# A hybrid decoder layer on eight cores: GLA as one chain of single slots beside the projections, halo units beside the last GLA, ScalarE's side steps behind the first exponential

## The chip, the cores and the metric

One Trainium2 chip, one program on all 8 of its cores, each with its own part of the batch. The metric is the device time in microseconds (us) of the slowest core. A core has TensorE (matmul), VectorE, ScalarE, GpSimd (POOL) and SyncE (SP, which here only issues DMAs), each with its own queue in order, and semaphores between them.

## What is computed

```python
D_MODEL, BATCH, SEQ, D_FF = 1024, 4, 4096, 2816
def hybrid_mixer(h, ...):
    proj = h @ w_in        # q, k, v of 8 x 64 attention heads; q, k (4 x 64), v (4 x 128), gate rank 16, r of GLA
    o_sb = stick_breaking_attention(...)   # w = exp(log_sigmoid(z) + sum over later keys of log_sigmoid(-z)), strictly causal
    log_a = log_sigmoid(g_lr @ gla_w_gate + gla_b_gate) / 16
    o_gla = gla_chunked(...)               # S_t = diag(a_t) S_(t-1) + k_t^T v_t, o_t = q_t S_t
    o = concat(head_rms_norm(o_sb) * g1, head_rms_norm(o_gla) * g2 * silu(g_r))
    return o @ w_out
def reference(x, c, ...):
    shift_a, scale_a, gate_a, shift_f, scale_f, gate_f = split(silu(c) @ w_ada + b_ada)
    x = layer_norm(ALPHA * x + (1 + gate_a) * hybrid_mixer(x * (1 + scale_a) + shift_a))
    h = x * (1 + scale_f) + shift_f
    y = (silu(causal_conv3(h @ w_ff_gate) + conv_b) * (h @ w_ff_up)) @ w_down
    return layer_norm(ALPHA * x + (1 + gate_f) * y)
```

## The kernel before

**Work and tiles.** A core writes 2048 rows of the output in four tiles t of 512 query rows (four blocks j of 128) and reads 4096 rows of its sequence as keys, 1024 new ones a tile. Attention is cut into 320 units of (tile t, head pair hp, key block kb): `UNITS`. Tile t has 4 x (8t + 8) units, so tile 1 starts at unit 32, tile 2 at 96, tile 3 at 192. In a unit TensorE makes scores (`z`), ScalarE takes Exp into ES and Ln into SP, TensorE adds the running sum of SP to the scores (`neg`), ScalarE takes Exp into WT, TensorE multiplies by V (`av`), and VectorE scales and adds into OACC. TensorE's iteration n is z(n+2), av(n), neg(n+1); z(n+2) waits for WT(n). ScalarE's iteration n is ES(n+1), WT(n), SP(n+1). Units of diagonal key blocks cover fewer of the 512 queries.

**Side steps.** Everything else is a list of steps laid between the iterations by `make_plan`. A step has a share on each engine, and every engine walks the same list `PL.items`. The steps are: `cv` (x in transposed form, scaled to HT and HTO: half of each on VectorE and half on POOL, with x loaded by SP), `fm` and `tm` (projections, 8 matmuls of 128x512 each, called a job below; weights are loaded by POOL into three FMW buffers and one TMW), `sr`/`srm` (silu of r: three instructions of ScalarE and a product, with r's result kept in its PSUM bank), `g1` to `g14` (one pair p of 128-row blocks of GLA; 16 pairs, state S2), `pr`/`mg` (modulation vectors, and w_out and w_down scaled on POOL and stored to DRAM), `hz he hn hw hv` (16 halo units: attention for the 32 rows ahead of the core's blocks, which the causal convolution needs), `hF` to `hX` (the halo's norm, output projection and layer norm), `dT dO dS dR dN dX` (D of tile t: mixer output, residual, layer norm, transposition), `hG eG eU eA eM` (E: gate and up, 22 chunks), `fD fU fS fR fN fW` (F: down projection in groups of PSUM banks, residual, layer norm, store). In the names of steps, S is the statistics on VectorE, R the root on ScalarE, N the scaling on VectorE and the gain and bias on POOL, W the store by SP.

**Order.** The planner adds credit at RATE for each unit and takes groups of steps while their weights fit, at most CAP groups a unit; `need` forces a projection five units before its use. GLA of tile t runs beside the attention projections of tile t+1, as groups that hold a back step of pair p and a front step of pair p+1, up to three steps or more a unit. The plan in numbers: the first projections of GLA end at unit 13, the last GLA step is at unit 153, then comes the step `sw` (SP drains its stores, loads LN gains, halo rows; POOL loads HMB), the halo and D0 take units 154 to 191, E0 192 to 232, F0 233 to 252, D1 252 to 264, E1 264 to 302, F1 302 to 321. D, E and F of tiles 2 and 3 come behind the last unit (the tail).

**Banks.** Of eight PSUM banks attention holds six. Side steps have banks 6 and 7 in turn (`bank_free` waits until the last user of a bank has been read); only in the tail do they have all eight.

**Lines.** All of TensorE's products go through `mm` (L756) and `more` (L760), ScalarE's through `act` (L1176), VectorE's through `vts`, `vtt`, `vstt`, `vcopy` (L1361, L1364, L1367, L1370), POOL's through `ptt` (L1878). ARENA is the SBUF region that all side buffers share.

Of the kernel before, what the change touches and what calls it, by code (L numbers as in the profile page):

```python
# [11 lines left out]
P = 128  # L12
# [22 lines left out]
RATE = {"p0": 2.0, "p": 1.5, "h": 1.2, "e": 1.15}  # L35
CAP = {"p0": 3, "p": 2, "h": 2, "e": 3}
# [24 lines left out]
FM_NAMES = ["Q0", "Q1", "Q2", "Q3", "K0", "K1", "K2", "K3", "LR", "GK0", "GK1", "GQ0", "GQ1"]  # L61
# [24 lines left out]
NXT = 4  # L86


class Plan:


    def __init__(self):
        self.items = []
        self.bank, self.cnt = {}, {}
        self.used = [0] * 8
        self.pos = {}
        self.rot = 0
        self.allowed = list(range(8))
        self.cum = 0.0

    def add(self, step, weight=0.0, jobs=(), banks=None):
        for key in jobs:
            if banks is None:
                b = self.allowed[self.rot % len(self.allowed)]
                self.rot += 1
            else:
                b = banks[jobs.index(key)]
            self.bank[key] = b
            self.cnt[key] = self.used[b]
            self.used[b] += 1  # L110
        self.cum += weight
        self.pos[step] = len(self.items)
        self.items.append(("S", step))
# [5 lines left out]
def gla_front(p):  # L119
    return [("g1", p), ("g2", p), ("g3", p), ("g4", p), ("g5", p)]  # L120


def gla_back(p):
    return [("g6", p), ("g7", p), ("g8", p), ("g9", p), ("g10", p), ("g11", p), ("g12", p), ("g13", p), ("g14", p)]


GLA_JOBS = {"g1": ("u",), "g3": ("cb", "qb"), "g6": ("tr",), "g7": ("a0", "a1"), "g8": ("b0", "b1"), "g9": ("o",),
            "g10": ("oh",), "g11": ("kv",)}
GLA_W = {"g1": 0.55, "g3": 1.0, "g6": 0.15, "g7": 0.35, "g8": 0.35, "g9": 0.45, "g10": 0.45, "g11": 0.3}


def step_jobs(s):
# [10 lines left out]
STEP_W = {"fm": 1.0, "tm": 1.0, "hfm": 0.25, "hr": 1.0, "dT": 0.3, "dO": 1.0, "dX": 0.6, "eG": 1.0, "eU": 1.0, "fD": 0.5,  # L143
# [3 lines left out]
def step_weight(s):  # L147
    if s[0] in GLA_W:
        return GLA_W[s[0]]
    return STEP_W.get(s[0], 0.0)  # L150

# [5 lines left out]
def macro_attn(t):  # L157

    out = []
    for n in ("Q0", "Q1", "Q2", "Q3"):  # L160
        out.append(("fm", t, n, 0))
        if t == 0:
            out.append(("hfm", n))
    out += [("fm", t, f"K{h}", hf) for h in range(4) for hf in range(2)]
    out += [("tm", t, "V", j) for j in range(8)]
# [3 lines left out]
def macro_lin(t):  # L169

    out = [("fm", t, n, hf) for n in ("LR", "GK0") for hf in range(2)]
    out += [("tm", t, "GV", j) for j in range(8)]
    out += [("fm", t, "GK1", hf) for hf in range(2)]
# [22 lines left out]
def macro_gla(t):  # L196

    slots = []
    fr = [gla_front(4 * t + i) for i in range(4)] + [[]]
    bk = [[]] + [gla_back(4 * t + i) for i in range(4)]  # L200
    for r in range(5):
        a, b = fr[r], bk[r]
        n = max(len(a), len(b))
        for i in range(n):
            g = []
            if i < len(b):
                g.append(b[i])
            if i < len(a):
                g.append(a[i])
            slots.append(g)  # L210
    return slots
# [12 lines left out]
def e_steps(t):  # L224
    out = []
    for i in range(NFC + 2):
        if 0 <= i - 2 < NFC:
            out.append(("eU", t, i - 2))
            out.append(("eM", t, i - 2))
# [9 lines left out]
def halo_and_first_out():  # L239

    ds = [s for s in d_steps(0) if s[0] != "dX"]
    out = []
    for u in range(16):
        front = [("hv", u - 1)] if u > 0 else []
        out += [front + [("hz", u), ("he", u)], [ds.pop(0)] if ds and u > 1 else [],
                [("hn", u), ("hw", u)], [ds.pop(0)] if ds and u > 1 else []]
    out += [[("hv", 15)], [("hF",)], [("hR",)], [("hM",)], [("hQ",)]]
    out += [[s] for s in ds]
    out += [[("hT",)], [("hO", 0)], [("hO", 1)], [("hS",)], [("hRR",)], [("hN",)], [("hX",)]]
    out += [[("dX", 0, kc)] for kc in range(8)]  # L250
    return [g for g in out if g]
# [3 lines left out]
               [[(0, 0), (0, 1), (1, 0), (1, 1)], [(2, 0), (2, 1), (3, 0), (3, 1)]]) for t in range(4)}  # L255
# [5 lines left out]

def make_plan():
    pl = Plan()
    prep = [("pr", q) for q in range(NPREP)]
# [6 lines left out]
    for s in conversions(0) + [("cvh",)] + macro_attn(0):  # L271
        pl.add(s, step_weight(s), step_jobs(s))


    stream = []
    groups_p = [[s] for s in macro_lin(0)]
    for t in range(1, 4):
        cvs, hv, gl = conversions(t), macro_attn(t), macro_gla(t - 1)
        beside = [[] for _ in gl]
# [2087 lines left out]
```

## Time and profile before

| | |
|---|---|
| median of two runs | 2308.45 us (2306.0 and 2310.89) |
| the profiled execution | 2307.2 us |
| its slowest core, span | 2305.6 us (the others 2282.1 to 2305.1) |
| TensorE busy | 1558.7 us, 68% |
| VectorE busy | 1355.1 us, 59% |
| ScalarE busy | 1080.7 us, 47% |
| POOL busy | 686.8 us, 30% |
| mean granted TensorE clock, core 0 | 0.833 of 2.4 GHz |
| DMA | 242.78 MB, mean 105 GB/s |

Busy times are sums over one execution on one core. The clock is the mean of what TensorE was granted, 1.0 for 2.4 GHz and 0.5 for 1.2. In rows of a timeline the brackets give the engine's idle time before the instruction and what released it.

### The profile page before, as it was taken

The page shows a single profiled execution, that of the slowest core. Times are in us where ns is not written, and L with a number is a line of the kernel's source. Part 1 is how long each engine was busy: PE and PEld are TensorE (multiplying, and loading weights), DVE is VectorE, ACT ScalarE, POOL GpSimd, SP SyncE. Part 2 cuts the span into 40 slices and gives each one's busy share as a digit, 9 for nine tenths or more (in the row PEclk, how much of TensorE's full clock was granted, in tenths as well). Part 3 has the DMA queues.
Part 4 walks back from the last instruction along what each step waited for, and adds up shares of the span by engine and source line. Part 5 has one row for each costly group of instructions (what it writes and reads, how often), then busy time and mean ns, then how long its engine had stood idle before and what let it go on. Part 6 is the DMA issues. An engine that isn't in the chain of part 4 may idle for free.

```text
span 2305.6 us, 34892 instructions; the slowest of 8 cores (2282.1 to 2305.6 us)
## 1 busy us (share of the span) xinstructions
PE 1558.7 (68%) x9320; PEld 734.2 (32%) x9320; DVE 1355.1 (59%) x2644; ACT 1080.7 (47%) x1557; POOL 686.8 (30%) x535
## 2 busy tenths in 40 slices
PE   1594769677867785545545777866688865964884
PEld 1232333333333333322222333322333323421431
DVE  4344666567667664533455887538678546814752
ACT  0043336535655474444554786744689611500330
POOL 1256537644423431000021222013221024324323
PEclk9996879778968896656666898887799987998998
DMA  8645434532554251040002566352122453454344
GB/s 215 150 92 151 118 82 102 148 89 55 131 135 103 55 135 39 10 135 10 3 1 38 126 123 135 99 173 76 42 74 81 119 174 99 142 168 169 113 146 153
DMA packets 134689, 242.78 MB, mean 105 GB/s; under 512 B 26131, under 2 KB 36164, under 8 KB 132454
## 3 DMA queue, kind: packets, MB, share of 16 engines
q1 hardware_dynamic: 115222, 203.45, 28.6%
q0 software_dynamic: 19280, 37.10, 10.6%
q8 instruction: 85, 1.39, 0.3%
q14 instruction: 102, 0.84, 0.1%
HBM read 245.45 MB, written 32.15 MB: 120 GB/s over the span
## 4 chain that ended last, share of the span: by engine, by line
PE 38%; DVE 26%; issue 14%; DMA 9%; ACT 7%; POOL 3%; SPq 2%; DVEq 1%; ACTq 0%; POOLq 0%
PE PP L756 32%; DVE ARENA L1367 5%; DVE OACC L1364 5%; DVE ARENA L1364 5%; PE PP L760 5%; DVE ARENA L1361 5%; DMA ARENA<-wd_s 4%; POOL ARENA L1878 3%; ACT ES L1176 2%; ACT WT L1176 2%; ACT ARENA L1176 2%; DMA VA<-w_ada 1%; DMA ARENA<-xt 1%; DVE ARENA L1370 1%; ACT SP L1176 1%
## 5 line engine op out<-in xcount | busy, mean ns | idle before, releaser
L756 PE MATMUL PP<-ARENA 128*128 128x512 bf16 (+5 forms) x4408 | 1012.5, 383 | 244.0 <-DMA ARENA<-wd_s 61.9
L1878 POOL TENSOR_TENSOR ARENA<-ARENA 128x512 f32<-128x512 f32 (+3 forms) x286 | 441.8, 1547 | 1089.8 <-DVE ARENA L1361 567.2
L756 PEld LDWEIGHTS PP<-ARENA 128*128 128x128 bf16 (+2 forms) x4408 | 421.4, 104 | 802.3 <-issue 459.4
L1176 ACT ACTIVATE ES<-PP 128x1024 f32<-128x1024 f32 (+3 forms) x320 | 285.0, 891 | 377.5 <-PE PP L760 258.3
L1176 ACT ACTIVATE WT<-PP 128x1024 bf16<-128x1024 f32 (+3 forms) x320 | 285.3, 892 | 29.6 <-PE PP L760 28.9
L1176 ACT ACTIVATE SP<-ES 128x1024 bf16<-128x1024 f32 (+3 forms) x320 | 296.8, 928 | 0.6 <-issue 0.3
L756 PE MATMUL PP<-QT,KT 64*128 64x512 bf16 (+3 forms) x640 | 135.5, 403 | 230.2 <-ACT WT L1176 229.6
L1176 ACT ACTIVATE ARENA<-ARENA 128x512 f32<-128x512 f32 (+1 forms) x330 | 207.6, 629 | 159.7 <-DVE ARENA L1364 135.9
L1361 DVE TENSOR_SCALAR FA<-PP 128x8 f32<-128x8 f32 (+3 forms) x304 | 49.4, 162 | 333.9 <-PE PP L756 330.5
L1364 DVE TENSOR_TENSOR OACC<-OACC,FA 128x512 f32<-128x512 f32 (+3 forms) x304 | 224.2, 738 | 32.5 <-DVE FA L1361 1.1
L760 PE MATMUL PP<-SP,CBF 128*128 128x512 bf16 (+3 forms) x640 | 206.0, 409 | 7.1 <-ACT SP L1176 6.0
L1364 DVE TENSOR_TENSOR OACC<-OACC,PP 128x512 f32<-128x512 f32 (+3 forms) x304 | 183.4, 603 | 32.0 <-DVE OACC L1364 0.5
L756 PE MATMUL PP<-VA,WT 128*128 128x65 bf16 x2176 | 137.3, 208 | 76.1 <-DVE OACC L1364 74.9
L1176 ACT ACTIVATE ARENA<-PP 128x512 f32<-128x512 f32 (+4 forms) x129 | 56.6, 464 | 259.3 <-PE PP L756 154.0
L756 PEld LDWEIGHTS PP<-QT,KT 64*128 64x128 bf16 x640 | 35.6, 95 | 353.3 <-issue 349.4
L756 PEld LDWEIGHTS PP<-VA,WT 128*128 128x128 bf16 x2176 | 103.7, 107 | 137.5 <-issue 137.3
L1367 DVE SCALAR_TENSOR_TENSOR ARENA<-PP,SMALL,ARENA 128x508 f32<-128x508 f32 (+1 forms) x176 | 131.0, 744 | 19.5 <-DVE ARENA L1367 0.9
L1367 DVE SCALAR_TENSOR_TENSOR ARENA<-ARENA,PP 128x512 f32<-128x512 f32 (+1 forms) x66 | 43.5, 683 | 150.8 <-PE PP L756 139.4
L1176 ACT ACTIVATE DST<-DST 128x1 f32<-128x1 f32 x64 | 13.0, 203 | 238.5 <-DVE DST L1641 235.5
L756 PE MATMUL PP<-CF,ARENA 128*128 128x128 f32 (+2 forms) x320 | 62.8, 363 | 62.7 <-DVE ARENA L1367 47.8
L1939 POOL TENSOR_SCALAR ARENA<-ARENA,CACT 128x512 f32<-128x512 f32 x56 | 95.4, 1703 | 24.4 <-DMA ARENA<-w_ada 23.5
L1370 DVE COPY ARENA<-PP 128x512 f32<-128x512 f32 (+6 forms) x120 | 66.3, 552 | 52.1 <-PE PP L756 43.0
(99 smaller groups left out, 1235.1 us busy)
## 6 DMA issues: line engine op xcount, KB each, us to landing
ARENA<-wd_s SPq DMA_DIRECT2D x176, 256.0 KB, 3.1
ARENA<-xt SPq DMA_DIRECT2D x96, 256.0 KB, 3.8
ARENA<-wg_s SPq DMA_DIRECT2D x66, 256.0 KB, 2.7
ARENA<-wu_s SPq DMA_DIRECT2D x66, 256.0 KB, 2.7
ARENA<-w_ada SPq DMA_DIRECT2D x64, 256.0 KB, 3.3
ARENA<-wfm POOLq DMA_DIRECT2D x48, 256.0 KB, 4.5
ARENA<-wtm POOLq DMA_DIRECT2D x12, 1024.0 KB, 10.0
ARENA<-w_down SPq DMA_DIRECT2D x44, 256.0 KB, 3.4
```

Of the source, the lines that this page charges most:

```text
L756: return e.matmul(out, lhsT=lhsT, rhs=rhs, start=start, stop=stop)
L760: return e.matmul(out, lhsT=lhsT, rhs=rhs, start=False, stop=True, skip_group_check=True)
L1176: return e.activation(out=out, in_=in_, func=func, bias=bias, scale=scale)
L1361: return e.tensor_scalar(out=out, in0=in0, scalar1=s1, scalar2=s2, op0=op0, op1=op1)
L1364: return e.tensor_tensor(out=out, in0=in0, in1=in1, op=op)
L1367: return e.scalar_tensor_tensor(out=out, in0=in0, scalar=scalar, in1=in1, op0=op0, op1=op1)
L1370: return e.tensor_copy(out=out, in_=in_)
L1878: return e.tensor_tensor(out=out, in0=in0, in1=in1, op=op)
L1939: e.tensor_scalar(out=st, in0=st, scalar1=CACT[:, b:b + 1], scalar2=None, op0=ALU.mult, op1=ALU.bypass).then_inc(pp, 1)
```

## The change

The planner is written anew. (1) Ahead of unit 0 stand only Q0, K0 and V (11 full jobs, where 20 stood); the order of weights alternates Q and K. (2) GLA is one list of 120 slots for all 16 pairs, seven slots a pair, one slot a unit; `g3`, `g4` and `g5` are split into a K side and a Q side (`q3`, `q4`, `q5`), and waits go to the half that is needed. (3) `gates` says for a step which steps must stand in an earlier unit. Projections fill up to three jobs a unit at a credit of 2.1, then 2.0. (4) A step takes the least recently used free bank, and one that is held (r, halo scores) is passed over. (5) Halo units start three units behind the last `srm`, one half a unit, beside GLA; HMB's load becomes the step `hL`. The switch comes behind both. (6) ScalarE does the side steps of a unit behind the first Exp of the next (`scalar_order`). (7) TK has six buffers in place of four, SL and CT three in place of two, `eU`/`eM` follow `eG` by three chunks in place of two, F of tiles 2 and 3 is one group of eight banks in place of two of four (22 weight loads in place of 44), and layer norms of a group take all statistics, then all roots.

```diff
-RATE = {"p0": 2.0, "p": 1.5, "h": 1.2, "e": 1.15}
-CAP = {"p0": 3, "p": 2, "h": 2, "e": 3}
+RATE = {"p0": 2.1, "p": 2.0, "h": 1.2, "e": 1.15}
+CAP = {"h": 2, "e": 3}
...
+GLA_BACK = ((("g6",), 0), (("g7",), 1), (("g8",), 2), (("g9",), 3), (("g10", "g11"), 4), (("g12",), 5), (("g13",), 6), (("g14",), 7))
+GLA_FRONT = ((("g1", "g2"), 0), (("g3", "g4"), 1), (("q3", "q4"), 2), (("g5",), 3), (("q5",), 6))
+ROUND = 7
+
+
+def gla_slots():
+
+    slots = [[] for _ in range(ROUND * 17 + 1)]
+    for p in range(16):
+        for steps, at in GLA_BACK:
+            slots[ROUND * (p + 1) + at] += [(k, p) for k in steps]
+    for p in range(16):
+        for steps, at in GLA_FRONT:
+            slots[ROUND * p + at] += [(k, p) for k in steps]
+    return [g for g in slots if g]
...
+def gates(s):
+
+    k = s[0]
+    if k == "g1":
+        return [("fm", s[1] // 4, "LR", (s[1] % 4) // 2)]
+    if k == "g3":
+        return [("hr",)] if s[1] == 0 else []
+    if k == "g5":
+        return [("fm", s[1] // 4, f"GK{g}", (s[1] % 4) // 2) for g in range(2)]
+    if k == "q5":
+        return [("fm", s[1] // 4, f"GQ{g}", 0) for g in range(2)] + ([("hfm", f"GQ{g}") for g in range(2)] if s[1] == 0 else [])
+    if k == "g9":
+        return [("tm", s[1] // 4, "GV", 2 * (s[1] % 4) + x) for x in range(2)] + ([("hsrm",)] if s[1] == 0 else [])
+    if k == "g14":
+        return [("srm", s[1])]
+    if k == "cv" and s[1] >= 3:
+        t, r = divmod(s[1], 3)
+        if r == 0:
+            return [("srm", 4 * t - 1)] + ([("hsrm",)] if t == 1 else [])
+        return [("tm", t - 1, "GV", 7)]
+    if k == "fm":
+        t, n = s[1], s[2]
+        if n[0] in "QK" and t > 0:
+            return [("cv", 3 * t + (0 if n[0] == "Q" else 1 + s[3]), 3)]
+        if n == "LR" and t > 0:
+            return [("g2", 4 * t - 1)]
+        if n[0] == "G" and t > 0:
+            return [("q5", 4 * t - 1)]
+    if k == "tm" and s[1] > 0:
+        t, n, j = s[1], s[2], s[3]
+        if n == "V":
+            return [("cv", 3 * t + 1 + j // 4, 3)]
+        if n == "GV":
+            return [("g11", 4 * (t - 1) + j // 2)]
+        return [("g14", 4 * (t - 1) + j)]
+    return []
...
+    for i in range(NFC + 3):
+        if 0 <= i - 3 < NFC:
+            out.append(("eU", t, i - 3))
+            out.append(("eM", t, i - 3))
...
+        out += [([("hv", u - 1)] if u > 0 else []) + [("hz", u), ("he", u)], [("hn", u), ("hw", u)]]
+    return out + [[("hv", 15)]]
...
-               [[(0, 0), (0, 1), (1, 0), (1, 1)], [(2, 0), (2, 1), (3, 0), (3, 1)]]) for t in range(4)}
+               [[(j, hf) for j in range(4) for hf in range(2)]]) for t in range(4)}
...
+        acc = min(acc, 2.0) + RATE["p0" if n < U_FIRST[1] else "p"]
+
+        if r_open and gap_of[r_open[0]] < n:
+            emit(r_open[1], n)
+            r_open = None
...
+        if hl_at is not None and n >= hl_at + 3 and halo:
+            for s in halo.pop(0):
+                emit(s, n)
+                acc -= step_weight(s)
+        if slots and all(open_gate(s, n) for s in slots[0]):
+            for s in slots.pop(0):
+                emit(s, n)
+                acc -= step_weight(s)
+        if mg_at and mg_at[0] <= n:
+            emit(mg_at[1], n)
+            acc -= step_weight(mg_at[1])
+            mg_at = None
+        for _ in range(2 if n < U_FIRST[1] else 1):
+            if conv and open_gate(conv[0], n):
+                emit(conv.pop(0), n)
+        jobs = 0
+        while heavy:
+            s = heavy[0]
+            late = s in need and need[s] - 4 <= n
+            if (acc < 0.5 or jobs == 3) and not late:
+                break
+            if s[0] == "fm" and s[2][0] == "Q" and s[1] >= 2 and n < U_FIRST[s[1] - 1]:
+                break
+            if not open_gate(s, n):
+                break
+            if (s[0] == "hr" or (s[0] == "tm" and s[2] == "R")) and r_open:
+                break
+            if s[0] == "tm" and s[2] == "R" and n < gap_of[("tm", s[1], "GV", 7)] + 4:
+                break
+            emit(heavy.pop(0), n)
+            jobs += 1
+            acc -= step_weight(s)
+            if s[0] == "tm" and s[2] == "R":
+                i = 4 * s[1] + s[3]
+                emit(("sr", i), n)
+                r_open = (("sr", i), ("srm", i))
+            elif s[0] == "hr":
+                emit(("hsr",), n)
+                r_open = (("hsr",), ("hsrm",))
+        if qi < NPREP and mg_at is None:
+            emit(("pr", qi), n)
...
+    stream = [[("sw",), ("dL", 0)] + [("dK", 0, j) for j in range(4)]]
+    stream += halo_end_and_first_out()
+    at_e = len(stream)
...
+def scalar_order():
+
+    out, late, seen = [], [], False
+    for pos, (kind, arg) in enumerate(PL.items):
+        if pos == PL.tail_at:
+            out += late
+            late, seen = [], False
+        if kind == "I":
+            out += [("E", arg)] + late + [("I", arg)]
+            late, seen = [], True
+        elif seen:
+            late.append((kind, arg))
+        else:
+            out.append((kind, arg))
...
-        def iteration(n):
+        def first_exp(n):
             if 0 <= n + 1 < NU:
                 u = n + 1
                 N = UNITS[u].N
@@ -1191,6 +1272,8 @@
                 if u > 0:
                     e.wait_ge(sm["c_l"], u)
                 act(ES[:, :, 0:N], ZZ[u % 2][:, :, 0:N], AF.Exp).then_inc(sm["c_e"], 1)
+
+        def iteration(n):
             if 0 <= n < NU:
...
```

## Rows read from the trace of the kernel before

**Rows 1.** The page's first line, of the slowest core.

```profile
span 2305.6 us, 34892 instructions; the slowest of 8 cores (2282.1 to 2305.6 us)
```

**Rows 2.** Stages: length, PE, PEld, DVE, ACT, POOL busy, clock, DMA share, GB/s.

```profile
188.00:337.00 149.00, 91.48 (x557) 48.48 (x558) 91.04 (x197) 46.90 (x92) 74.73 (x63) 0.76 0.48 117
337.00:409.00 72.00, 60.16 (x383) 27.39 (x380) 43.21 (x84) 45.05 (x63) 49.57 (x38) 0.89 0.41 96
409.00:603.00 194.00, 146.58 (x873) 77.47 (x874) 128.30 (x266) 90.10 (x136) 97.23 (x77) 0.81 0.40 101
...
874.00:1004.00 130.00, 72.30 (x468) 44.72 (x468) 71.97 (x177) 64.19 (x98) 9.49 (x8) 0.62 0.04 12
...
1065.00:1262.00 197.00, 103.67 (x854) 51.59 (x855) 93.00 (x196) 98.23 (x148) 26.60 (x16) 0.65 0.05 8
1262.00:1462.00 200.00, 148.14 (x1022) 65.04 (x1020) 157.07 (x374) 150.51 (x194) 48.08 (x60) 0.90 0.55 119
```

**Rows 3.** The same stages, ScalarE's instructions that touch ES: busy, count, clock.

```profile
188.00:337.00 149.00, 27.31 (x39) 0.76 0.48 117
337.00:409.00 72.00, 28.27 (x33) 0.89 0.41 96
409.00:603.00 194.00, 56.23 (x64) 0.81 0.40 101
...
874.00:1004.00 130.00, 38.77 (x43) 0.62 0.04 12
...
1065.00:1262.00 197.00, 55.72 (x64) 0.65 0.05 8
1262.00:1462.00 200.00, 79.53 (x83) 0.90 0.55 119
```

**Rows 4.** Waits from 188 to 1262 us: in total, how often, the longest.

```profile
PE PP L756 <- ACT WT L1176: 189.1, 72, 10.6
...
ACT ARENA L1176 <- PE PP L756: 153.5, 48, 27.1
ACT GST L1176 <- DVE GST L1361: 116.4, 16, 12.4
...
ACT ARENA L1176 <- PE PP L760: 105.2, 32, 14.5
```

**Rows 5.** Timeline, the end of the start: start, us, engine, line, what.

```profile
83.36 0.67 DVE L1361 TENSOR_SCALAR QT<-PP 128x512 bf16<-128x512 f32 x1
...
109.01 0.69 DVE L1370 CAST VA<-PP 128x512 bf16<-128x512 f32 x1 [1.03 <-PE PP L756]
...
121.09 0.69 DVE L1370 CAST VA<-PP 128x512 bf16<-128x512 f32 x1 [1.03 <-PE PP L756]
...
121.62 1.02 ACT L1176 ACTIVATE ES<-PP 128x1024 f32<-128x1024 f32 x1 [112.36 <-PE PP L760]
```

**Rows 6.** Timeline, one unit with a halo unit's steps.

```profile
1030.30 1.01 ACT L1176 ACTIVATE ES<-PP 128x1024 f32<-128x1024 f32 x1
1031.21 1.02 ACT L1176 ACTIVATE WT<-PP 128x1024 bf16<-128x1024 f32 x1
...
1032.37 0.61 PE L756 MATMUL PP<-QT,KT 64*128 64x512 bf16 x2 [3.50 <-ACT WT L1176]
```

**Rows 7.** The tail: stages F2 and D3, a wait, four instructions of norms.

```profile
2016.00:2085.60 69.60, 44.16 (x176) 16.49 (x176) 12.70 (x23) 4.54 (x10) 12.44 (x6) 0.95 0.61 182
2085.60:2145.00 59.40, 26.06 (x128) 14.33 (x128) 33.33 (x53) 2.43 (x12) 28.36 (x12) 0.77 0.32 114
...
PE PP L756 <- DMA ARENA<-wd_s: 49.6, 39, 4.9
...
2120.97 0.81 DVE L1361 TENSOR_SCALAR ARENA<-ARENA,DST 128x1024 f32<-128x1024 f32 x1
2127.53 2.80 DVE L1361 TENSOR_SCALAR ARENA<-ARENA,DST 128x1024 f32<-128x1024 f32 x1
...
2291.07 10.16 POOL L1878 TENSOR_TENSOR ARENA<-ARENA 128x1024 f32<-128x1024 f32 x4 [21.38 <-DVE ARENA L1361]
```

More of the change, by code:

```diff
@@ L96, in __init__, with free_banks, add @@
         self.pos = {}
-        self.rot = 0
         self.allowed = list(range(8))
[L99 to L107, printed above, removed]
+        self.last = [-1] * 8
+        self.held = {}
+    def free_banks(self):
+        return [b for b in self.allowed if b not in self.held.values()]
+    def add(self, step):
+        for key in step_jobs(step):
+            b = min(self.free_banks(), key=lambda x: self.last[x])
+            self.last[b] = sum(self.used)
             self.bank[key] = b
@@ L236, in e_steps, with halo_units @@
     return out
-def halo_and_first_out():
-    ds = [s for s in d_steps(0) if s[0] != "dX"]
+def halo_units():
     out = []
     for u in range(16):
[L244 to L251, printed above, removed]
+        out += [([("hv", u - 1)] if u > 0 else []) + [("hz", u), ("he", u)], [("hn", u), ("hw", u)]]
+    return out + [[("hv", 15)]]
@@ L262, in make_plan, with with_norm @@
+def with_norm(groups, norm, t):
+    out = []
+    late = t == 3
+    for i, g in enumerate(groups):
+        out.append((norm.pop(0) if norm else []) + g)
+        if late and ("fW", t - 1, 1) in out[-1]:
+            out.append([("dK", t, 2), ("dK", t, 3)])
+            late = False
+    return out + [g for g in norm if g]
 def make_plan():
     pl = Plan()
-    prep = [("pr", q) for q in range(NPREP)]
     after = {}
@@ L330, in with_norm @@
-    def with_norm(groups, norm, t):
-        out = []
-        for i, g in enumerate(groups):
-            out.append(norm.pop(0) + g if norm else g)
-            if not norm and i >= 6 and ("dK", t, 2) not in sum(out, []):
-                out.append([("dK", t, 2), ("dK", t, 3)])
-        return out
+    first = macro_attn(0)
+    for s in conversions(0) + [("cvh",)] + first[:12]:
+        pl.add(s)
+    heavy = first[12:] + macro_lin(0)
+    conv = []
+    for t in range(1, 4):
+        conv += conversions(t)
+        heavy += macro_attn(t) + macro_lin(t)
@@ new lines, in make_plan, with emit, open_gate @@
+    slots = gla_slots()
+    halo = halo_units()
+    gap_of = {}
+    need = {}
+    for n_, u in enumerate(UNITS):
+        if u.kb >= 8 * u.t:
+            need.setdefault(("fm", u.t, f"K{u.hp}", (u.kb - 8 * u.t) // 4), n_)
+            need.setdefault(("tm", u.t, "V", u.kb - 8 * u.t), n_)
+        need.setdefault(("fm", u.t, f"Q{u.hp}", 0), n_)
+    def emit(s, n):
+        pl.add(s)
+        gap_of[s] = n
+    def open_gate(s, n):
+        return all(x in gap_of and gap_of[x] < n for x in gates(s))
@@ L643, in build_program @@
     TMW = cv.take([P, 8, 512], BF16)
+    HT_AT = cv.off
     HT = cv.take([P, 8, 1024], BF16)
```

407 lines of the change are left out of this document (180 added, 227 removed), and 4 rows, old and new, of the table sem_names.

## The prediction

> **What bounds the kernel now.** I read the page first [rows 1], then the stages, cut where the plan changes its work [rows 2], the instructions on ES in the same stages [rows 3], the waits of the middle stretch [rows 4], and three close-ups: the start [rows 5], one halo unit [rows 6] and the tail [rows 7].
>
> Two instructions touch ES in each attention unit (the first Exp writes it, the Ln reads it), so half the count in [rows 3] is the number of units. That gives a pace: 149 us for 19.5 units is 7.6 us, then 4.4 (337 to 409), 6.1 (409 to 603), 6.0 (874 to 1004), 6.2 (1065 to 1262) and 4.8 (1262 to 1462). ScalarE alone would need 2.75: its three attention instructions start 0.91 us apart [rows 6]. The reader is to see that the slow stages are not full. Beside projections alone TensorE is busy 60.2 of 72 us at clock 0.89; where GLA runs it is 91.5 of 149, 72.3 of 130, and in the halo 103.7 of 197, at clock 0.76, 0.62 and 0.65 [rows 2]. So no engine bounds units 14 to 191: a handoff does. From 188 to 1262 us ScalarE waits 116.4 us in 16 waits for the GLA's mean squares (GST), 153.5 and 105.2 us for TensorE's side steps, and TensorE 189.1 us for the second Exp [rows 4]. [Rows 6] shows how: ScalarE's queue has the side step, then ES, then WT; TensorE's next unit waits 3.50 us for WT, though WT's own input was ready before the side step. Each side step thus stops both engines in turn. From 1262 on TensorE is busy 148 of 200 us at clock 0.90, ScalarE 151 and VectorE 157: little is to be had there.
>
> **The change part by part.**
>
> *Start.* TensorE does 11 full jobs before unit 0 in place of 20. Jobs there are evicted every (121.09 - 109.01)/7 = 1.73 us, and Q0 is evicted at 83.4 [rows 5]. After it come K0 twice and V eight times, 17.3 us, and a small one: attention starts at about 103 in place of 121.6. That is -19 us; the nine jobs are paid beside units, below. K0's and V's weights are among those loaded first.
>
> *Where the steps fall.* By hand through the new rules (credit 2.1 a unit below unit 32, then 2.0; a job costs 1, a GLA period of 7 units 3.6; no step before its gate): the first projections are done at unit 19. GLA slots run at one a unit from 20, stall 2 at 53, 6 to 10 around each of 77 and 115, 3 around 90 and 129, and end near 160. Attention's projections for the next tile wait for 12 conversions at one a unit (62 to 73, 100 to 111). The halo goes from 140 to 172. The switch is at 173, D0 has 16 units (two groups each, weight 16.5 at 1.2), so E0 starts at 189, where it started at 192. Almost nothing moves into or out of the window: the gain must come from the pace.
>
> *The pace.* (a) 20 units with 27 jobs and five R jobs: 4.4, the pace of [rows 3] for jobs alone; attention's early units are short ones but jobs are more: 88. (b) 93 units with about 1.2 jobs and a single GLA slot. Their TensorE work is some 1.4 + 1.2 x 1.8 + 0.9 = 4.4 us (a job is 1.73 and its handoff; attention and slot are my estimate of what the stages' busy times leave beside their jobs), and the best mixed stages keep it 75% busy [rows 2]; with WT no longer behind ES I take 83%, so 5.35: 498. (c) 24 units with a slot and a conversion: 2.75 and about 1.6 for a slot, since four slots of seven hold a step of ScalarE's: 106. (d) 23 units of slot and halo half-unit. A halo unit now costs two periods of about 12.5 us together (6.2 each, [rows 3]); ES leaves both cycles, 0.91 each, so 5.45 a period, and a slot adds 1.2: 152. (e) 13 periods of halo alone: 71. (f) D0 in 16 units with the halo's end: the switch now loads weights, gains and rows just before D0 needs them, some 15 us uncovered: 110. Together 1025 us, E0 at 103 + 3 + 1025 = 1131, before 1262. ScalarE's GST waits fall inside this sum; where they went, nothing else is late, because g12 is one slot ahead of g13 and its DVE work has a whole unit. Bounds: if (b) keeps 6.1, the pace of 409 to 603, it costs 70 more; if it gets 4.4, 88 less.
>
> *Moved past queues.* In ScalarE's queue each side step moves behind the next ES and stays ahead of WT. ES needs only its own scores, so nothing waits on a late one. HMB's load moves out of the switch, on POOL, behind two waits for projections long done. Conversions no longer come three to a unit, so SP's x loads and POOL's weight loads meet shorter waits. Against that, R's result holds one of the two side banks from its unit to the next, and a halo's scores do so always: then each GLA job waits for the eviction before it. I cost this at the 1.2 of (d), and bound it by 0 and by 1.7 a job (0.69 of eviction and the 1.03 of VectorE's gap in [rows 5]).
>
> *E, F, D in the window.* Three SL and CT buffers, statistics of two tiles before their roots, all four row loads of the next tile ahead: 1262 to 1866 is 604 us; I take 20 off, between 0 and 50.
>
> *Tail, 440 us.* F2 and F3 need 22 weight loads in place of 44. F2 took 69.6 us, TensorE 44.2 busy [rows 7], 49.6 us of waits on wd_s in the whole tail. A chunk is now 16 matmuls, 3.5 us, against a load of about 4 us asked for two chunks ahead: 11 chunks of 3.8, 42 us, so -22 for each of the two (with the stage's ends left as they are). But norms no longer run under the second half. At the end two tiles cost POOL 10.2 us after the last matmul; now four cost 20.3, and eight evictions and four statistics stand ahead (3 and 3 us more): +15. In D3 POOL has eight tiles of about 5 us where it had six (28.4 busy of 59.4 us): +6. D2 keeps six tiles and has its rows loaded: -10. Sum -22 - 22 + 15 + 6 - 10 = -33, so 407.
>
> One row speaks against packing VectorE and POOL closer. VectorE's 128x1024 scaling takes 0.81 us by itself and 2.80 while POOL works [rows 7]. The Trainium skill (Advanced Engine Details and Errata, Mode Summary) says that GpSimd and VectorE's two-port instructions block each other. By that rule, which the two rows bear out, the tail's norms would lose up to 2 us a tile, if they were on VectorE's path. Four tiles wait for POOL's 5 us each anyway, so the sum leaves it out.
>
> **Sum.** 1131 + 584 + 407 = 2122 us of span against 2305.6. The profiled run took 2307.2, the median is 2308.45: so about 2124.
>
> **Rivals.**
> 1. *The handoffs stay.* Stage (b) keeps 6.1 us, the held bank serialises (d) to 8.2: +70 +37, 2230. For it: one PSUM bank for up to three jobs. Against: the waits that rows show are ScalarE's, not TensorE's for banks.
> 2. *TensorE's clock follows.* Fuller stages showed clock 0.89 and 0.90 [rows 2]. If (b) runs at the pace of 337 to 409, -88: 2035.
> 3. *Slower.* Every job in (a) and (b), 151 of them, waits for the eviction of the one before, 1.7 us each: +257, 2380. Place: bank_free on TensorE with VectorE's copy as its releaser. It decides from 1.5 us a job. For it: both allowed banks are in use and q5 alone puts six VectorE instructions ahead of copies. Against: two banks carried two jobs a unit at 4.4.
> 4. *It does not do what it says.* The steps are spread but wait for the same chain, since GLA's recurrence and the gates set the pace: E0 no earlier but for the start's 19 us, which nine jobs take back, and half of the tail's 33: 2290.
> 5. *Ports.* VectorE's scalings and conversions stretch beside POOL by 2 us on some 15 tiles on the path: +30, 2155. This is the rule above, at its worst.
>
> **How the numbers follow.** Forecast 0.50, with its own range 2060 to 2190; handoffs stay 0.20; clock 0.10; slower 0.06; does nothing 0.07; ports 0.07. The range 2030 to 2245 leaves out the slower and the idle case and a little on either side. Two per cent, about what can be told from no change, is 46 us: faster is below 2262. Faster has forecast, handoffs (most), clock and ports: 0.85. Same 0.08, slower 0.07.
>
> **What would show it.** Attention's first Exp near 103; GST waits below 30 us in place of 116.4; the wait of TensorE for WT below half of 189; E0 near 1130; clock above 0.75 between 190 and 870; F2 and F3 at 42 us; a last stretch of 35 us without TensorE. I would be wrong if TensorE waits for VectorE's evictions in the GLA stages, if E0's first work is later than 1200, or if the switch leaves a hole of over 30 us.

## The result and the profile after

| | before | after |
|---|---|---|
| median | 2312.84 us (30 runs) | 2321.54 us (31 runs) |
| ratio, 95% interval | | 1.0046, 1.0028 to 1.0064 |
| span of the slowest core | 2305.6 us | 2311.6 us (core 4) |
| TensorE / VectorE / ScalarE / POOL busy | 1558.7 / 1355.1 / 1080.7 / 686.8 us | 1551.7 / 1365.5 / 1090.2 / 681.8 us |
| first unit's WT | 124.8 us | 106.2 us |
| E0's first work | 1262 us, unit 192 | 1264.8 us, unit 188 |
| WT of the last unit | 1865.7 us | 1898.6 us |
| from there to the end | 440 us | 413 us |

The ratios leave out runs in which a die had a lower clock (for one version below, e15, that leaves a single time), while the medians are of all runs. The forecast was 2124 us. The kernel takes 0.5 per cent longer than before, within what counts as the same. The last rows of the table say where: 19 us gained at the start are gone again by E0, 131 units take the place of 127 behind it, and the tail gives 27 back.

The stages after, in the columns of [rows 2], and under them ScalarE's instructions on ES, as in [rows 3]:

```profile
span 2311.6 us, 34614 instructions; the slowest of 8 cores (2295.9 to 2311.6 us)
```

```profile
170.00:289.00 119.00, 78.82 (x434) 38.35 (x438) 62.90 (x134) 51.38 (x92) 67.91 (x56) 0.75 0.56 134
289.00:603.00 314.00, 216.04 (x1262) 113.11 (x1283) 186.50 (x385) 139.83 (x209) 150.16 (x120) 0.77 0.36 89
603.00:971.00 368.00, 259.60 (x1492) 126.44 (x1520) 217.01 (x422) 180.81 (x248) 110.24 (x99) 0.80 0.38 93
971.00:1081.00 110.00, 65.44 (x521) 38.01 (x526) 55.17 (x147) 62.40 (x95) 2.24 (x2) 0.59 0.02 6
...
1265.00:1490.00 225.00, 162.80 (x1065) 70.90 (x1085) 161.11 (x385) 156.78 (x205) 48.65 (x60) 0.89 0.51 112
1899.00:2312.00 413.00, 283.58 (x1271) 130.54 (x1295) 242.92 (x368) 90.32 (x168) 142.52 (x80) 0.86 0.36 111
```

```profile
289.00:603.00 314.00, 84.38 (x96) 0.77 0.36 89
603.00:971.00 368.00, 107.97 (x114) 0.80 0.38 93
```

From 289 to 603 us 48 units take 6.5 us each, from 603 to 971 us 57 take 6.5. The stages are even now, as the plan wants, but none is as fast as 337 to 409 was [rows 3], and TensorE is busy 69 and 71% of them, less than the 76% of 409 to 603 before. The waits from 170 to 1265 us, columns as in [rows 4]:

```profile
ACT ARENA L1257 <- PE PP L835: 206.5, 63, 6.6
PE PP L835 <- ACT WT L1257: 174.3, 85, 4.6
ACT ES L1257 <- PE PP L835: 150.3, 50, 19.8
...
ACT ES L1257 <- PE PP L839: 123.5, 71, 14.6
...
PE PP L835 <- DVE ARENA L1455: 58.7, 42, 4.8
PE PP L835 <- DVE ARENA L1461: 51.3, 28, 4.8
...
ACT GST L1257 <- DVE GST L1452: 6.4, 4, 2.3
```

The GST waits (116.4 us in [rows 4]) are down to 6.4 us. But TensorE still waits 174 us for WT, and oftener (85 times, 72 before), and ScalarE 206 us for side steps. TensorE also waits 110 us for VectorE, nearly all of it up to the end of an instruction that empties a side bank. One unit's timeline, the slot of g7 and g3 with g4, shows the cycle:

```profile
735.99 1.02 ACT L1257 ACTIVATE ES<-PP 128x1024 f32<-128x1024 f32 x1
...
736.91 0.64 PE L835 MATMUL PP<-ARENA 128*128 128x260 bf16 x2
...
738.12 0.76 DVE L1455 TENSOR_TENSOR ARENA<-PP,CF 128x260 bf16<-128x260 f32 x2
738.65 1.78 PEld L835 LDWEIGHTS PP<-CF,ARENA 128*128 128x128 f32 x8 [1.59 <-issue]
738.68 2.04 PE L835 MATMUL PP<-CF,ARENA 128*128 128x128 f32 x8 [1.13 <-DVE ARENA L1455]
...
740.88 0.66 ACT L1257 ACTIVATE ARENA<-PP 128x256 f32<-128x256 f32 x2 [3.87 <-PE PP L835]
741.42 1.03 ACT L1257 ACTIVATE WT<-PP 128x1024 bf16<-128x1024 f32 x1
...
742.60 0.61 PE L835 MATMUL PP<-QT,KT 64*128 64x512 bf16 x2 [1.87 <-ACT WT L1257]
```

ES ends at 737.0. Then ScalarE's queue has g4, which waits 3.87 us for g3's matmuls. These take 2.04 us, and before that they wait 1.13 us for VectorE to empty one of the two side banks, as g7 has filled both. WT stands behind g4, and the next unit's scores wait for WT. Moving the side step behind ES took ES out of this cycle; WT and both engines stayed in it.

### The profile page after: what moved, and what is told of

It reads as the page before. It is cut to its first block, busy times and chain, and to the rows that moved or that the text cites. A ratio compares the mean times of both kernels' runs of the same rounds, so it can differ in the third digit from the quotient of the medians.

```text
span 2311.6 us, 34614 instructions; the slowest of 8 cores (2295.9 to 2311.6 us)
## 1 busy us (share of the span) xinstructions
PE 1551.7 (67%) x9159; PEld 740.6 (32%) x9320; DVE 1365.5 (59%) x2644; ACT 1090.2 (47%) x1557; POOL 681.8 (29%) x535
## 4 chain that ended last, share of the span: by engine, by line
PE 38%; DVE 24%; issue 16%; ACT 10%; DMA 7%; POOL 3%; DVEq 1%; SPq 1%; ACTq 1%; POOLq 0%
PE PP L835 32%; DVE OACC L1455 5%; DVE ARENA L1458 5%; DVE ARENA L1455 4%; PE PP L839 4%; ACT WT L1257 4%; DVE ARENA L1452 4%; ACT ARENA L1257 4%; POOL ARENA L1975 3%; DMA ARENA<-wd_s 2%; ACT SP L1257 2%; DVE ARENA L1461 1%; DMA ARENA<-xt 1%; DVE DST L1733 1%; DMA KT<-w_ada 1%
## 5 line engine op out<-in xcount | busy, mean ns | idle before, releaser
L835 PE MATMUL PP<-ARENA 128*128 128x512 bf16 (+3 forms) x4316 | 997.4, 384 | 248.0 <-DVE ARENA L1461 84.3
L1455 DVE TENSOR_TENSOR OACC<-OACC,FA 128x512 f32<-128x512 f32 (+3 forms) x304 | 237.2, 780 | 32.7 <-DVE FA L1452 1.5
L839 PE MATMUL PP<-SP,CBF 128*128 128x512 bf16 (+3 forms) x571 | 186.4, 403 | 22.7 <-ACT SP L1257 13.8
L835 PE MATMUL PP<-CF,ARENA 128*128 128x128 f32 (+2 forms) x320 | 69.9, 379 | 92.0 <-DVE ARENA L1458 47.9
```

The lines of the kernel that those rows point to most:

```text
L835: return e.matmul(out, lhsT=lhsT, rhs=rhs, start=start, stop=stop)
L839: return e.matmul(out, lhsT=lhsT, rhs=rhs, start=False, stop=True, skip_group_check=True)
L1455: return e.tensor_tensor(out=out, in0=in0, in1=in1, op=op)
```

## The experiments

Each was timed beside the kernel before. Units are counted by the starts of WT, but for the table of experiment 9.

**1. Where ScalarE's side steps stand.** Four places in its queue, nothing else changed. `late` is the list of side steps of a unit:

```diff
-            out += [("E", arg)] + late + [("I", arg)]
+            out += late + [("E", arg), ("I", arg)]               # e1_old_order
+            out += [("E", arg), ("W", arg)] + late + [("I", arg)]  # e7_between: W is WT, I only SP
+            out += [("E", arg), ("I", arg)] + late               # e2_behind_ln
```

> The changed kernel with ScalarE's side steps back ahead of the first Exp (the order of the kernel before). Theory A (ScalarE's queue: a side step still stands ahead of the second Exp, and TensorE's next unit waits for that one; putting it behind the first Exp saves at most that Exp, 0.9 us, where the wait is long enough): some 110 of units 13 to 170 hold such a step, half of the 0.9 us is seen, and E gets back the 25 us it lost: 20 to 60 us slower than the changed kernel in the first part, 25 faster in E0, so 2315 to 2360. Theory B (TensorE's own chain of two banks and half clock sets the unit, ScalarE is idle anyway): no difference before unit 188, so 2295 to 2320.

> The changed kernel with ScalarE's side steps one instruction later: behind the second Exp (WT), still ahead of the Ln (SP). If what costs is that TensorE's next unit waits for WT behind a side step, nearly all of the 2320 to 2192 is had here already: 2190 to 2230. If what costs is that the whole chain of the next unit (SP, its matmul, WT) starts late, this gains about half or less: 2250 to 2300. If only the order against ES counted, nothing: 2320.

> The changed kernel with ScalarE's side steps of a unit behind all three attention instructions of the next unit (first Exp, second Exp, Ln). Theory A: the second Exp no longer stands behind a step that waits for TensorE, the 206 us in which side steps wait for TensorE between 170 and 1265 us go for the most part, and the GLA slots with g3 and q3 fall from about 7.4 us a unit to 5 to 6: 2150 to 2230. Theory B (banks and TensorE): the same chain neg, g7, eviction, g3 remains on TensorE, so the time stays within 20 us of 2321; the side step that comes later even frees its bank later, +10.

| side steps stand | median | ratio, 95% interval |
|---|---|---|
| ahead of ES (e1_old_order) | 2361.96 us | 1.0219, 1.0185 to 1.0252 |
| behind ES (the changed kernel) | 2321.54 us | 1.0046, 1.0028 to 1.0064 |
| behind WT (e7_between) | 2251.70 us | 0.9762, 0.9735 to 0.9789 |
| behind SP (e2_behind_ln) | 2192.04 us | 0.9479, 0.9420 to 0.9538 |

Each place further back is worth 40 to 70 us. The first row (2 us above the range expected for it) also says that the change without its new order in ScalarE's queue would cost 2.2%. With the steps between WT and SP the wait for WT falls to 36.2 us and another appears, that of the mask's sums (L839) for SP:

```profile
PE PP L839 <- ACT SP L1257: 83.0, 64, 2.9
...
PE PP L835 <- ACT WT L1257: 36.2, 36, 1.7
```

All three activations of a unit lie in one cycle with TensorE, so a side step costs wherever it parts them. Behind SP (172 to 1158 us of that run) the list reads:

```profile
ACT ARENA L1257 <- PE PP L835: 97.8, 49, 4.9
...
PE PP L835 <- DVE ARENA L1455: 72.2, 43, 4.4
PE PP L835 <- DVE ARENA L1461: 62.4, 32, 4.7
...
PE PP L835 <- ACT WT L1257: 52.3, 46, 3.1
```

TensorE's wait for WT is down from 174 to 52 us, and its largest cause of waiting is now VectorE's evictions (135 us, 110 in the changed kernel).

Shorter waits are not all of the gain. The stretch from WT of unit 20 to WT of unit 137, in the changed kernel, in e2 and in e14 (experiment 9), on the slowest core of each and in the columns of [rows 2]:

```profile
216.00:971.00 755.00, 526.72 (x3040) 266.29 (x3094) 451.48 (x905) 348.44 (x509) 305.53 (x256) 0.78 0.40 97
...
199.00:901.00 702.00, 510.79 (x3096) 251.04 (x3094) 464.86 (x908) 347.77 (x512) 310.54 (x259) 0.82 0.43 106
...
198.00:857.00 659.00, 483.55 (x3100) 235.88 (x3098) 450.06 (x916) 345.22 (x514) 311.62 (x260) 0.86 0.46 113
```

TensorE's work in these units is nearly the same (56 matmul records are missing in the first row), but the granted clock is 0.78, 0.82 and 0.86, and its busy time falls with it, from 527 to 511 and 484 us. On the mean of the eight cores it is busy 537, 503 and 484 us and idle 217, 190 and 169. So of the 61 us from the first to the second 27 are less idle time, and of the 40 from the second to the third 21; the rest is the same work done at a higher clock.

**2. The same order on the old plan.** 138 of the old plan's 159 side-step entries go behind SP; the other 21 are read by TensorE in their own unit or free a bank that it needs there.

```diff
-        for kind, arg in PL.items:
+        for kind, arg in scalar_order():   # late steps behind E and I, but those of held_back()
```

> The kernel before with its own plan; only ScalarE's queue is changed: 138 of its 159 side-step entries beside attention go behind ES, WT and SP of the next unit (the other 21 are read by TensorE in the same unit, or free a bank that it needs there). If ScalarE's order is what costs, whatever the plan: in the changed kernel the same move was worth 2362 to 2192, 7.2 per cent; here, with one in eight left, 4 to 6 per cent of 2308: 2170 to 2215. If the order is only worth much beside single slots, as a whole unit passes between a step and its reader there, while here readers in the next unit come late: 2260 to 2308.

2235.82 us, ratio 0.9661 (0.9626 to 0.9695), between the two ranges expected. The order in one queue brings 3.4% without the plan. With the new plan it is 5.2%: the plan, start and tail included, is worth some 44 us beside it, and cost some 50 without it (e1 against before). The waits of this run, 183 to 1157 us:

```profile
ACT ARENA L1242 <- PE PP L822: 109.3, 29, 27.9
...
PE PP L822 <- ACT WT L1242: 52.1, 45, 3.2
...
ACT GST L1242 <- DVE GST L1432: 43.8, 11, 9.3
```

**3. Fewer, fuller slots.** Four slots a pair in place of seven, on the changed kernel.

```diff
-GLA_BACK = ((("g6",), 0), (("g7",), 1), (("g8",), 2), (("g9",), 3), (("g10", "g11"), 4), (("g12",), 5), ...
+GLA_BACK = ((("g6", "g7"), 0), (("g8", "g9"), 1), (("g10", "g11", "g12"), 2), (("g13",), 3), (("g14",), 4))
-GLA_FRONT = ((("g1", "g2"), 0), (("g3", "g4"), 1), (("q3", "q4"), 2), (("g5",), 3), (("q5",), 6))
-ROUND = 7
+GLA_FRONT = ((("g1", "g2"), 0), (("g3", "g4", "q3", "q4"), 1), (("g5",), 2), (("q5",), 3))
+ROUND = 4
```

> The changed kernel with four slots a pair of GLA in place of seven (g6 g7 | g8 g9 | g10 g11 g12 | g13, and g1 g2 | g3 g4 q3 q4 | g5 | q5), so two units of four hold a wait of ScalarE for TensorE's fp32 products, where three of seven did. Theory A (each stopped unit costs, few stops are better): 16 x about 4 us less, 2250 to 2290. Theory B (each GLA job waits for the eviction of the one before, more of them in a unit only make that unit longer): 2310 to 2360. Theory C, the reason for the change (a step whose input comes from the unit before costs nothing): slower, since g8 and g9, g10 and g12 now wait inside a unit: 2340 or more.

2333.77 us, 1.0097 (1.0063 to 1.0131). Stopping ScalarE in fewer units does not pay here. A slot now fills up to five banks (g8, g9, g3 and q3) with two to be had, and those units take TensorE 10.8 us (5.1 without a slot); that the banks are the reason was not tested by itself.

**4. The switch.** The gains' loads go last, and the attention rows' go first, ahead of w_out's 2 MB.

```diff
-            for dst, src in ((LN1G, ln1_g), (LN1B, ln1_b), (LN2G, ln2_g), (LN2B, ln2_b)):   # in switch()
+                if arg == ("dK", 0, 3):                                                     # behind the rows
+                    for dst, src in ((LN1G, ln1_g), (LN1B, ln1_b), (LN2G, ln2_g), (LN2B, ln2_b)):
...
```

> The changed kernel with the four broadcast loads of layer norm gains (2 MB) issued behind the rows and weights of D0, and the first two on_s tiles ahead of the 2 MB of w_out. At unit 172 TensorE waits 20.2 us for on_s with attention behind it. If it is the order of the loads, 8 to 12 us of that hole go: 2309 to 2314. If it is the switch itself or the loads' volume, nothing changes.

2319.65 us, 1.0028 (1.0009 to 1.0048): some 2 us, too little to be told from nothing. The wait itself does hang on the order of the loads. It is one wait in the changed kernel, and two smaller ones in e6 (1150 to 1270 us):

```profile
1185.21 1.01 PE L1053 MATMUL PP<-CBF,ARENA 128*128 128x128 bf16 x8 [20.17 <-DMA ARENA<-on_s]
...
PE PP L1053 <- DMA ARENA<-on_s: 6.5, 1, 6.5
PE PP L835 <- DMA ARENA<-wout_s: 5.5, 1, 5.5
```

Unit 172 falls from 23.2 to 9.6 us, unit 173 grows from 5.4 to 11.7 as it now waits for w_out, and from the switch to E0 the kernel wins 5 us of 103.

**5. Is VectorE's order the next bound?** On e2: inside a unit the evictions of projections go ahead of VectorE's conversions and of g5, q5, g12, g14.

```diff
-        for kind, arg in PL.items:
+        for kind, arg in vector_order():   # settle(): cv, and g5, q5, g12, g14 if no g step follows, last
```

> The variant with ScalarE's side steps behind the Ln (2192), and on VectorE, inside each unit, the steps that free no PSUM bank (conversions, and g5, q5, g12, g14 where no later GLA step of the unit follows) behind the projections' evictions. In the trace of that variant TensorE waits 60 us for VectorE's copies out of side banks and 72 us for L1455 between 200 and 1055 us, once 4.7 us for one copy behind three scalings and a conversion. If VectorE's queue has become the bound of the middle stages: 20 to 70 us less, 2120 to 2170. If the other waits take it back, as they did in the change itself: 2180 to 2200. If the delayed steps come late for their own readers: above 2200.

2209.78 us, 0.9573 (0.9549 to 0.9597), some 20 us worse than e2. This order does not help. That the delayed steps came late for their own readers, as expected for a time above 2200, was not followed in the trace.

**6. Loads in pieces.** In the changed kernel two units, 245 and 315, take 18.2 and 18.3 us. The first:

```profile
1539.70 2.15 SPq L2223 DMA_DIRECT2D ARENA<-xq  x4
...
1541.94 17.76 SPq L2251 DMA_DIRECT2D ARENA<-wd_s  x5
...
1557.45 1.86 PE L835 MATMUL PP<-ARENA 128*128 128x512 bf16 x4 [12.84 <-DMA ARENA<-wd_s]
```

The change puts WOUT's 2 MB and four row loads of 0.5 MB of the next tile just ahead of F's own weight loads. On e2, WOUT goes in eight pieces, and the four row loads are spread over chunks as well:

```diff
+            if t < 3 and gi == (2 if t < 2 else 0) and 0 < c < 9:
+                out[-1].append(("dW", t + 1, c - 1))     # WOUT[:, kc, :], one eighth
+            if t < 2 and gi == 3 and c in (1, 3, 5, 7):
+                out[-1].append(("dK", t + 1, c // 2))
...
```

> The variant at 2192 with the 2 MB load of WOUT for the next tile cut into eight loads, one to each of eight fD chunks, and the four row loads spread as well; the attention rows' load by itself. If the holes of 15 us at units 245 and 315 are the weight loads of fD queued behind these 4 MB, both go and 20 to 30 us with them: 2162 to 2172, windows without holes there. If the loads are needed in that time anyway and DMA is the bound, the holes break into smaller ones and the time stays: 2185 to 2195.

2176.48 us, 0.9415 (0.9380 to 0.9450), 16 us less than e2, where 20 to 30 were expected. Units 233 to 252 fall from 4.74 to 4.33 us each and units 302 to 319 from 4.82 to 4.19: (0.41 x 19) + (0.63 x 17) = 18.5 us. The Trainium skill (Perfetto Trace Analysis, DMA Optimizations) says that splitting DMAs may let the work finish sooner if the engines are generally idle; this run agrees, with 16 us; in e2 the DMA share from E0 to the last unit (1158 to 1771 us) is 0.43.

**7. F's groups.** On e2 one part of the change is undone, and the next tile's loads move with the groups.

```diff
-               [[(j, hf) for j in range(4) for hf in range(2)]]) for t in range(4)}
+               [[(0, 0), (0, 1), (1, 0), (1, 1)], [(2, 0), (2, 1), (3, 0), (3, 1)]]) for t in range(4)}
...
```

> The variant at 2192 with one part of the change undone: F2 and F3 in two groups of four banks, as before, in place of one of eight. By my sum eight banks bring 22 us for each of F2 and F3 and cost 15 at the end and 6 in D3: undone, about 23 us more, 2215. If the halved weight loads are given back at the end, where four tiles' norms stand alone: 2185 to 2200.

2185.08 us, 0.9468 (0.9448 to 0.9487): no worse than e2 with 2192.04. The tail is 413 us long with one group of eight and with two of four. The version of 6 with the old groups:

> The version meant to be best: the changed kernel with side steps behind the Ln, WOUT and rows in pieces (2176), and F2 and F3 in two groups of four as before (7 us less than one of eight in the last runs). If the two add: 2165 to 2175. If the groups of four only seemed faster: 2176 to 2182.

2172.89 us, 0.9406 (0.9363 to 0.9449), which overlaps 6: no difference is shown.

**8. The slots' own matmuls.** On 6, the matmuls of g1, g3 and q3 are done in bf16 on constants in place of fp32 on the decays, so this kernel leaves the true decays out.

```diff
-                               LL[:, x * 256 + g * 128:x * 256 + (g + 1) * 128], TRIS if x else SUPS, True, True)
+                               IDB, NEGU, True, True)
...
```

> The version at 2176 with the matmuls of g1, g3 and q3 in bf16 on constants in place of fp32 on the decays, same shapes and waits; the true decays are left out of the output. In the traces one pair's g1 takes 2.07 us and g3 2.04 to 4.04 at half clock. My forecast priced a slot at 1.2 to 1.6 us, without the longer matmuls of g1 to g3. If TensorE's own time in the slots is what the middle stages are short of, 16 pairs give 4 to 6 us each: 2080 to 2112. If these matmuls lie in TensorE's waits for VectorE and ScalarE: 2150 to 2176.

2150.23 us, 0.9306 (0.9255 to 0.9357): 26 us, or 1.6 a pair, less than g1 alone takes. These fp32 products are the smaller part of a slot's price. The clock takes some of the gain back: from unit 20 to 137 it is 0.80 here and 0.82 in 6.

**9. No third bank in a slot.** Units grouped by what they hold, 20 to 137 (23 in the last row only), mean us of one, from TensorE's product with V in one unit to that in the next. This stretch holds TensorE's side steps of the unit. (From WT to WT, a unit of e12 and e14 holds TensorE's side steps of the unit before, as neg and WT come ahead of them. The expectations of e14 and e16 count so, and their figures for g7 and g8 belong in part to the slots before.)

| unit holds | changed kernel | e12 | e14 |
|---|---|---|---|
| no slot, 1.9 jobs | 5.05 | 4.97 | 4.65 |
| g7 with g3, g4 / g7 alone | 8.32 | 7.67 | 7.64 |
| g8 with q3, q4 / g8 alone | 8.60 | 7.00 | 5.29 |
| g10, g11 | 8.57 | 7.85 | 6.53 |
| g12 / g12 with g3, g4, q3, q4 | 4.20 | 4.36 | 6.61 |
| g6, g14 with g1, g2 / with q5 | 8.83 | 7.93 | 4.34 |
| all 118 units | 6.46 | 5.95 | 5.63 |

The slots with g7 and g3 fill three banks, and so do those with g8 and q3. With a job beside them a fourth. In e12 the timeline shows a third fill also for g6, g1 and a projection:

```profile
727.15 1.72 DVE L1462 SCALAR_TENSOR_TENSOR ARENA<-ARENA,GST 128x128 bf16<-128x128 f32 x4
728.79 0.47 DVE L1456 TENSOR_SCALAR ARENA<-S,ARENA 128x128 bf16<-128x128 f32 x2
729.18 0.41 DVE L1465 COPY ARENA<-PP 128x512 bf16<-128x512 bf16 x1
...
729.74 3.17 PE L839 MATMUL PP<-ARENA 128*128 128x512 bf16 x8 [4.44 <-DVE ARENA L1465]
```

TensorE stands 4.44 us, for a copy of 0.41 that is queued behind VectorE's attention steps and g14. The Trainium skill (Perfetto Trace Analysis, Matmuls) has independent groups rotate through PSUM banks so that one is emptied beside the next; with two banks a third fill in a unit has nothing to rotate to. The edit spreads the fills:

```diff
-GLA_FRONT = ((("g1", "g2"), 0), (("g3", "g4"), 1), (("q3", "q4"), 2), (("g5",), 3), (("q5",), 6))
+GLA_FRONT = ((("g1", "g2"), 3), (("g3", "g4", "q3", "q4"), 5), (("g5",), 6), (("q5",), 7))   # e14, e16
+GLA_FRONT = ((("g1", "g2"), 3), (("g3", "g4"), 5), (("q3", "q4", "g5"), 6), (("q5",), 7))    # e15
```

e14 and e15 make it on e12, e16 on the changed kernel.

> The best version so far (side steps behind the Ln, loads in pieces, groups of four; 2173) with the GLA's front steps on other slots of the round of seven: g1 with g9, g3 and q3 in the slot of g12, g5 with g13, q5 with g14, so that no slot writes more than two banks. In the version at 2176 a unit that holds g7 and g3 (three bank fills with two side banks) takes 8.0 us and one with g8 and q3 7.2, against 5.0 for a unit of two jobs and no slot. If these units are long because the third fill waits for VectorE's eviction: both fall to 5 to 6, the slots of g9 and g12 rise by 1 to 2, and 15 rounds gain 1 to 3 us each: 2130 to 2160. If their length is the work of ScalarE and VectorE for g4, q4 and g5 wherever it stands, now with a shorter way to its readers: 2170 to 2190.

> The changed kernel as it is (side steps behind ES alone) with the same new places of the front steps. In it the unit of g7 and g3 takes 10.3 us. If a third bank fill is what makes ScalarE's step late, and with it WT, in that unit: 2270 to 2300 against 2320. If the step stands before WT wherever it is and g4 and q4 together only stop more: 2315 to 2335.

> As the version at 2128, but q3 and q4 one slot behind g3 and g4 again (with g13 and g5), still never more than two bank fills from the GLA in a slot. In the trace of 2128 TensorE's waits for VectorE's GLA steps are no shorter in sum (97 + 34 us against 73 + 56), while ScalarE's wait for TensorE's side steps halved, 103 to 50 us: g4 and q4 in one visit. If the gain of 45 us came from not filling a third bank: 2125 to 2140 here too. If it came from one visit of ScalarE in place of two: 2155 to 2175.

| | time | ratio, 95% interval |
|---|---|---|
| e14 | 2128.37 us | 0.9211, 0.9193 to 0.9229 |
| e15 | 2137.36 us, one run | none |
| e16 | 2275.21 us | 0.9835, 0.9793 to 0.9877 |

The new places bring 45 us on e12 and 46 on the changed kernel alone. Undoing the single visit for g4 and q4 gives back 9 of them in that one run. The waits of e14, 171 to 1117 us:

```profile
PE PP L839 <- DVE ARENA L1459: 96.9, 44, 11.6
...
PE PP L839 <- ACT WT L1261: 54.0, 45, 3.1
ACT ARENA L1261 <- PE PP L839: 49.7, 29, 4.4
PE PP L839 <- DVE ARENA L1465: 33.5, 22, 3.8
```

ScalarE's wait for side steps fell from 103 us in e12 to 50. TensorE's for VectorE did not (130 us in sum, 128 in e12), but it is another wait. One of each kind, the first row from e12 and the other two from e14:

```profile
593.97 2.05 PE L839 MATMUL PP<-CF,ARENA 128*128 128x128 f32 x8 [4.25 <-DVE ARENA L1459]
...
477.05 1.29 DVE L1459 TENSOR_TENSOR ARENA<-GQH,ARENA 64x4 bf16<-64x4 f32 x2
...
478.63 0.59 PE L839 MATMUL PP<-ARENA 128*128 128x260 bf16 x2 [5.87 <-DVE ARENA L1459]
```

In e12 the fp32 products of g3 and q3 wait 48.2 us in 27 waits for VectorE to empty a bank of g7 or g8; in e14 1.5 us in one wait. So the wait of g3 and q3 for a third bank is gone, and the slots with g8 and with g6 are shorter. The slot with g7 is not (7.67 to 7.64), though it fills two banks now: it waits 31.4 us in 11 waits for the products of q5 on VectorE, which the new places put one unit ahead of g7 in place of two. That was not tested; q5 back in its old place is the next thing to try. Another 11.6 us are one wait in unit 23, where VectorE itself waits for x. No run here splits the 45 us between the banks, the single visit and the clock, which is 0.82 in e12 and 0.86 in e14. e14 is 7.9% faster than the kernel before and the best found.

## Why the prediction was wrong, by its own steps

- **Start**: right. -19 forecast, -18.6 measured; the first ES is at 103.0.
- **Where the steps fall**: right within two or three units (slots from 20, GLA's end at 158, switch 171, E0 at 188). No halt of a gate is to blame.
- **Pace, the step that failed.** (a) to (f) were to take 1025 us from the first WT to E0; they took 1158.6. Units 0 to 19 took 110 (88 forecast), the 117 with slots 755 (604), the last 51 up to E0 293 (333; the halo was cheaper than I made it). The sentence at fault is in (b): 5.35 us a unit, "with WT no longer behind ES". I had read in [rows 6] that TensorE waits for WT, and then costed a move that leaves each side step ahead of WT. TensorE's work was sized right, 4.4 us a unit and 4.6 measured (537 us for 117 units, mean of the cores), but it is busy 71% of that stretch and not 83%. With the steps behind SP (e2), first WT to E0 takes 1050 us, which gives back 108 of the 134 missed, but only 54 of them in the units with slots. Those still take 701 us, 97 above the forecast, and 658 in e14. So the place against WT is a third of the miss there; the new places of the front steps bring 50 more on the changed kernel (e16), and some 54 stay open. Even in e14 TensorE is busy only 74% of these units.
- **Price of a slot**: too low. The sum of busy times gave 1.2 to 1.6 us. A slot's price is what it keeps waiting: the four dearest take 8.3 to 8.8 us against 5.1 for a unit with two jobs. Rival 3 named the mechanism (a wait for a side bank with VectorE as its releaser), but spread it evenly over 151 jobs (the counts in (a) and (b) add up to 144) and put it at 0.06. TensorE waits 110 us for VectorE here, and the new places bring 46 us (e16), far below the 257 of that rival.
- **The signs**: five came as forecast, the first Exp at 103.0, the GST waits at 6.4 us, the clock at 0.77 from 190 to 870 us, F2 and the last stretch. The wait for WT did not (174 us, below half of 189 forecast), nor did E0. Two of the three signs of being wrong came true: TensorE waits for VectorE's evictions, and E0 is later than 1200.
- **The other rivals**: rival 1 had what happened, handoffs that stay, with too small a price: (b) at 6.1 us, where the units take 6.5. Rival 2, the clock, follows only once the order is changed (0.82 in e2, 0.86 in e14). Rival 5 was not needed: beside POOL the scaling takes 2.80 us again, and the last stretch is as long as forecast.
- **Rival 4** gave 2290, and the result comes nearest to it, but for another reason: no gate or recurrence sets the pace, since the same plan runs in 2192 us and less.
- **What became of the GST waits**: 6.4 us, as said, but ScalarE stands as long as it did, at another instruction. Its waits for side steps are nearly the same (259 us before, 240 now), while ES waits 274 us for its scores, where it waited 139 us from 188 to 1262 us before:

```profile
ACT ES L1176 <- PE PP L760: 75.8, 40, 8.4
ACT ES L1176 <- PE PP L756: 62.9, 33, 5.6
```

- **E, F, D in the window**: 584 forecast, 634 measured. That stretch is paced by attention and ends with it. As E0 begins four units earlier, it holds 131 units where it had 127, at 4.84 us for 4.75: 19 us that I had not carried over. The early loads, costed as a gain, also made holes: 16 us by experiment 6.
- **Tail**: 407 forecast, 413 measured, but with terms that cancel otherwise. F2 runs in 42 us as said, and the waits for wd_s fall from 49.6 to 2.9 us. The end without TensorE is 35 us, as said. But F2 first waits 8.14 us for its eight banks, and D3 takes 71 us (59.4 in [rows 7]; +6 forecast, +12 measured). Experiment 7 shows no gain from eight banks in sum; the 27 us come from the rest, which no run here split.

F2's start and the end, in the changed kernel:

```profile
2032.39 1.01 PE L835 MATMUL PP<-ARENA 128*128 128x512 bf16 x2 [8.14 <-DVE ARENA L1455]
2033.62 32.91 PE L835 MATMUL PP<-ARENA 128*128 128x512 bf16 x139 [0.22 <-issue]
...
2265.43 10.70 PE L835 MATMUL PP<-ARENA 128*128 128x512 bf16 x47 [0.25 <-DMA ARENA<-wd_s]
...
2287.23 20.12 POOL L1975 TENSOR_TENSOR ARENA<-ARENA 128x1024 f32<-128x1024 f32 x8 [54.71 <-DVE DST L1452]
```

## What to carry to other kernels

Before a step is priced at its busy time, list what stands between it and the end of the cycle that it is put into: a step that waits for another engine must stand behind everything of the cycle, or it stops both engines wherever it parts the chain. Then count the buffers that each unit fills against those that it has, unit by unit; a mean over the stage hides the slot that fills a third bank. When a step is moved, look at who reads it too, as its reader may now come first. Count a unit by a mark of the engine whose work is meant, or the wrong slot is blamed. And where units of one loop pace a stretch, moving its start also moves their number.

## What the runs showed that I had not expected

- The order of 138 entries in one in-order queue is worth 3.4% by itself on a kernel in which no engine is busy over 68%.
- The granted clock is not fixed by the kind of work: over the same units 20 to 137 it is 0.78 in the changed kernel, 0.82 in e2 and 0.86 in e14, and TensorE's busy time for the same matmuls falls from 527 to 484 us.
- Fewer TensorE microseconds in fp32 did not come back in full: g1 alone is 2.07 us a pair, and all three sets of matmuls in bf16 brought 1.6.
